# A hybrid decoder step: index keys of two samples at a time, late top-k rounds, page numbers in registers

## The edit

The index keys of two samples are transposed together (128 columns instead of 64), and the query blocks hold two samples, the second in the upper 64 partitions. The top-k rounds of the last prompt tile and of the decode samples move from the projection to the first 32 steps of the attention stage, and the number of rounds per unit depends on the column block. The page numbers of the first three pages of each sample are read once more behind the index pages and kept in registers; all later uses of these take the register.

```diff
--- before.py
+++ after.py
@@ -131,6 +131,8 @@
 
 def page_of(sp, s, b, n):
 
+    if (b, n) in s.pages:
+        return s.pages[b, n]
     return sp.value_load(s.ptab[0:1, NPAGE * b + n:NPAGE * b + n + 1], min_val=0, max_val=s.pool - 1)
 
 
@@ -226,6 +228,7 @@
 IDX_FROM = 12
 IDX_STEPS = [(t, h) for t in range(1, NT) for h in range(H)]
 TK_ROUNDS = TOPK // 8
+ROUNDS_AT = dict(qi=0, kw=0, ks=0, qs=1, vs=3, kd=0, qd=0, vd=3)
 
 
 def project(nc, io, s):
@@ -248,9 +251,9 @@
         score, score_s = [t for t in s.sel[1:]], s.sel_s
         zs = sb("zs", [NS, W])
 
-        pages_i = s.oT["d"][:].rearrange("p j t -> p (j t)")[:, 0:NS * NPAGE * DH].rearrange("p (b n d) -> p b n d", b=NS, n=NPAGE)
-        kTi = s.oT["s"][0:DH].rearrange("p j t -> p (j t)")[:, 0:2 * PAST].rearrange("p (a k) -> p a k", a=2)
-        qblk = sb("qblk", [DH, 72 * NS])
+        pages_i = s.oT["d"][:].rearrange("p j t -> p (j t)")[:, 0:NS * NPAGE * DH].rearrange("p (n b d) -> p n b d", b=NS, n=NPAGE)
+        kTi = s.oT["s"].rearrange("p j t -> p (j t)")[:, 0:2 * PAST].rearrange("p (a k) -> p a k", a=2)
+        qblk, newk = sb("qblk", [128, 80 * NS // 2]), sb("newk", [128, NS // 2])
         relu_s = sb("relu_s", [64, PAST + 1])
         wcol, wtmp, ew = sb("wcol", [64, 1]), sb("wtmp", [64, H]), sb("ew", [64, NS])
         z = [ps(f"z{n}", [128, W]) for n in range(3)]
@@ -258,9 +261,9 @@
         xs = [ps(f"xs{n}", [128, W]) for n in range(2)]
         ss = ps("ss", [64, PAST])
         (proj, z_free, squared, ms_ready, rs_ready, y_ready, turned, turn_out, pool_chain, chain, x_ready, x_free, relu_done, relu_used,
-         wi_ready, ptab_in, pages_in, kTi_ready, ss_ready, samp, blk0, zs_ready) = map(sem, (
+         wi_ready, ptab_in, pages_in, kTi_ready, ss_ready, samp, blk0, zs_ready, newk_ready) = map(sem, (
              "proj z_free squared ms_ready rs_ready y_ready turned turn_out pool_chain chain x_ready x_free relu_done "
-             "relu_used wi_ready ptab_in pages_in kTi_ready ss_ready samp blk0 zs_ready").split())
+             "relu_used wi_ready ptab_in pages_in kTi_ready ss_ready samp blk0 zs_ready newk_ready").split())
         stored = [sem(f"stored{n}") for n in range(4)]
         lams_in, lam_sum, lam_exp, q_stored = map(sem, "lams_in lam_sum lam_exp q_stored".split())
         lams = t0[:, 0:4 * DH].rearrange("p (n d) -> p n d", n=4)
@@ -289,7 +292,8 @@
             for b in range(NS):
                 for n in range(NPAGE):
                     page = page_of(sp, s, b, n)
-                    sp.dma_start(pages_i[:, b, n, :], io["cache_idx_k"][0, page]).then_inc(pages_in, 16)
+                    sp.dma_start(pages_i[:, n, b, :], io["cache_idx_k"][0, page]).then_inc(pages_in, 16)
+            s.pages = {(b, n): page_of(sp, s, b, n) for b in range(NS) for n in range(NPAGE) if n < 3}
             for u, (k, i) in enumerate(UNITS):
                 p = ROWS[i]
                 if k in STORED:
@@ -350,10 +354,10 @@
                 n_p = len(IDX_STEPS)
                 if 2 <= ne < n_p + 2:
                     pe.wait_ge(x_free, ne - 1)
-                elif n_p + 2 <= ne < n_p + NS + 2:
+                elif n_p + 2 <= ne < n_p + NS // 2 + 2:
                     pe.wait_ge(kTi_ready, ne - 1 - n_p)
-                elif ne >= n_p + NS + 2:
-                    pe.wait_ge(x_free, ne - 1 - NS)
+                elif ne >= n_p + NS // 2 + 2:
+                    pe.wait_ge(x_free, ne - 1 - NS // 2)
                 ne += 1
                 return xs[(ne - 1) % 2]
 
@@ -381,23 +385,25 @@
                                      kiT[r:r + 64, 0:128 * (t + 1)], start=True, stop=True).then_inc(x_ready, 1)
                 if u == SAMPLE_AT:
                     pe.wait_ge(pages_in, 16 * NS * NPAGE)
-                    pe.wait_ge(blk0, 2)
-                    for step in range(NS + 1):
-                        if step < NS:
+                    pe.wait_ge(blk0, 3)
+                    for step in range(NS // 2 + 1):
+                        if step < NS // 2:
                             bank = take_bank()
                             for n in range(NPAGE):
-                                last = nc.tensor.transpose(bank[0:DH, 128 * n:128 * n + 128], pages_i[:, step, n, :], s.ident[:])
+                                last = nc.tensor.transpose(bank[:, 128 * n:128 * n + 128],
+                                                           pages_i[:, n, 2 * step:2 * step + 2, :].rearrange("p b d -> p (b d)"), s.ident[:])
                             last.then_inc(x_ready, 1)
                         if step == 0:
                             continue
                         b = step - 1
                         pe.wait_ge(kTi_ready, b + 1)
-                        last = nc.tensor.matmul(ss[:], qblk[:, 64 * b:64 * b + 64], kTi[:, b % 2, :], start=b == 0, stop=b == NS - 1)
+                        last = nc.tensor.matmul(ss[:], qblk[:, 64 * b:64 * b + 64], kTi[:, b % 2, :], start=b == 0, stop=b == NS // 2 - 1)
                         last.then_inc(ss_ready, 1)
 
                     bank = take_bank()
-                    for b in range(NS):
-                        nc.tensor.matmul(bank[0:64, 0:1], qblk[:, 64 * b:64 * b + 64], kiTs[0:DH, b:b + 1], start=b == 0, stop=b == NS - 1)
+                    pe.wait_ge(newk_ready, 2)
+                    for b in range(NS // 2):
+                        nc.tensor.matmul(bank[0:64, 0:1], qblk[:, 64 * b:64 * b + 64], newk[:, b:b + 1], start=b == 0, stop=b == NS // 2 - 1)
                     pe.wait_ge(wi_ready, TILES)
                     nc.tensor.matmul(bank[0:64, 8:16], s.c[0:NS, C_E:C_ET], wi[0:NS, NT, :], start=True, stop=True).then_inc(x_ready, 1)
                 if u == SAMPLE_AT + 1:
@@ -440,16 +446,16 @@
                         ins = nc.scalar.copy(kiT[:, 128 * i:128 * i + 128] if i < NT else kiTs[:], bank[:, 0:p])
                     elif k == "qi" and i == NT:
                         act.wait_ge(blk0, 1)
-                        ins = nc.scalar.copy(qblk[:].rearrange("d (b c) -> d b c", c=72)[:, :, 0:H],
-                                             bank[0:DH, 0:NS * H].rearrange("d (h b) -> d b h", h=H))
-                        ins.then_inc(blk0, 1)
+                        for r in range(2):
+                            dst = qblk[64 * r:64 * r + 64].rearrange("d (b c) -> d b c", c=80)[:, :, 8 * r:8 * r + H]
+                            nc.scalar.copy(dst, bank[0:DH, 0:NS * H].rearrange("d (h b r) -> d r b h", h=H, r=2)[:, r]).then_inc(blk0, 1)
                     else:
                         dst = (qiT if k == "qi" else s.T[k])[:, :, 128 * i:128 * i + p]
                         ins = nc.scalar.copy(dst, bank[:, 0:NB * p].rearrange("f (j t) -> f j t", j=NB))
                     if not (k == "qi" and i == NT):
                         ins.then_inc(turn_out, 1)
                     else:
-                        act.wait_ge(blk0, 2)
+                        act.wait_ge(blk0, 3)
                         act.sem_inc(turn_out, 1)
                     nt += 1
                 for t, h in extras.get(u, ()):
@@ -461,13 +467,16 @@
                     nc.scalar.activation(relu[:, nx % 2, 0:n], xs[nx % 2][:, 0:n], ACT.Relu, scale=DH ** -0.5).then_inc(relu_done, 1)
                     nx += 1
                 if u == SAMPLE_AT:
-                    for b in range(NS):
+                    for r in range(2):
+                        nc.scalar.copy(newk[64 * r:64 * r + 64, :], kiTs[64 * r:64 * r + 64, :].rearrange("d (b r) -> d r b", r=2)[:, r]
+                                       ).then_inc(newk_ready, 1)
+                    for b in range(NS // 2):
                         act.wait_ge(x_ready, nx + 1)
                         if b >= 2:
                             act.wait_ge(ss_ready, b - 1)
-                        nc.scalar.copy(kTi[:, b % 2, :], xs[nx % 2][0:DH, :]).then_inc(kTi_ready, 1)
+                        nc.scalar.copy(kTi[:, b % 2, :], xs[nx % 2][:]).then_inc(kTi_ready, 1)
                         nx += 1
-                    act.wait_ge(ss_ready, NS)
+                    act.wait_ge(ss_ready, NS // 2)
                     nc.scalar.activation(relu_s[:, 0:PAST], ss[:], ACT.Relu, scale=DH ** -0.5).then_inc(samp, 1)
                     act.wait_ge(x_ready, nx + 1)
                     nc.scalar.activation(relu_s[:, PAST:PAST + 1], xs[nx % 2][0:64, 0:1], ACT.Relu, scale=DH ** -0.5).then_inc(samp, 1)
@@ -575,9 +584,8 @@
 
                 while rounds:
                     take8(rounds.pop(0))
-                for t in range(1, NT):
+                for t in range(1, NT - 1):
                     nc.vector.tensor_scalar(score[t - 1][:], score[t - 1][:], TAKEN, MASKED, ALU.not_equal, ALU.mult)
-                nc.vector.tensor_scalar(score_s[:], score_s[:], TAKEN, MASKED, ALU.not_equal, ALU.mult)
 
             for u in range(U + 1):
                 if u == 2:
@@ -607,10 +615,10 @@
                     dve.wait_ge(relu_used, nx + 1)
                     dve.sem_inc(x_free, 1)
```

(20 more changed lines are left out.)

## The program it belongs to

```python
def dsa_attention(q, k, v, q_idx, k_idx, w_idx, q_pos, k_sel):
    causal = jnp.arange(k.shape[1])[None, :] <= q_pos[:, None]
    dots = jnp.einsum('bqhd,bkd->bqhk', q_idx, k_idx).astype(jnp.float32) * (DH_IDX ** -0.5)
    score = jnp.einsum('bqhk,bqh->bqk', jax.nn.relu(dots), w_idx.astype(jnp.float32))
    score = jnp.where(causal[None], score, -jnp.inf)
    _, idx = lax.top_k(score, k_sel)
    ...
    s = jnp.einsum('bqhd,bqkhd->bhqk', q, k_g).astype(jnp.float32) * (DH_DSA ** -0.5)
    p = jax.nn.softmax(jnp.where(valid[:, None], s, -jnp.inf), axis=-1)
    return jnp.einsum('bhqk,bqkhd->bqhd', p.astype(v.dtype), v_g)
...
g = cache[page_table]          # every cache is read through the page table
```

## Baseline

| what | before |
|---|---|
| time, median of 3 | 1262.45 us (1260.73 to 1262.82) |
| the profiled execution's own time, and its span | 1255.35 us, 1253.5 us |
| busy in the span: TensorE, VectorE, ScalarE, GpSimd | 1071.0, 453.8, 234.3, 265.5 us |
| first projection product of ks; first score product of attention | 73.89 us, 315.30 us |
| one decode sample in the index step (start to start on TensorE) | 1.56 us |
| first product of the merging stage; experts' part of the chain of waits from | 519.07 us, 738.95 us |

### Its profile

One profiled execution on the slowest core, in us unless ns is written; L12 is line 12 of the kernel. 1 busy time (PEld: TensorE's weight loads), 2 busy tenths in 40 slices (PEclk: granted clock), 3 DMA queues, 4 the chain that ended last, 5 costly groups with the idle time before them and its releaser, 6 DMA issues. The chain is left out here.

```text
span 1253.5 us, 16478 instructions
## 1 busy us (share of the span) xinstructions
PE 1071.0 (85%) x6061; PEld 553.8 (44%) x6061; DVE 453.8 (36%) x1209; ACT 234.3 (19%) x506; POOL 265.5 (21%) x242
## 2 busy tenths in 40 slices
PE   4989999879998999988899969998778787777783
PEld 2544444434454555522256544554344444443342
DVE  3325984997464556312143423211111011111110
ACT  2102212110233333222004311111110111101100
POOL 1012200220454343200200012322222222221211
PEclk9989999999999999898999969999999999999998
DMA  5141122014565433669829449999999999999991
GB/s 180 32 143 37 66 93 76 35 68 150 187 215 162 162 102 110 239 214 332 253 88 383 170 146 402 401 394 392 406 409 405 399 401 403 402 404 403 408 389 47
DMA packets 77124, 304.17 MB, mean 243 GB/s; under 512 B 22402, under 2 KB 22402, under 8 KB 64754
## 3 DMA queue, kind: packets, MB, share of 16 engines
q1 hardware_dynamic: 61618, 273.47, 57.1%
q0 software_dynamic: 9824, 16.98, 4.8%
q10 hardware_dynamic: 5600, 12.65, 2.8%
HBM read 290.03 MB, written 29.66 MB: 255 GB/s over the span
## 5 line engine op out<-in xcount | busy, mean ns | idle before, releaser
L372 PE MATMUL p_z<-k_w,k_xT 128*128 128x512 f32 (+2 forms) x528 | 215.1, 564 | 5.1 <-DMA k_w<-in_w_in 4.6
L372 PEld LDWEIGHTS p_z<-k_w,k_xT 128*128 128x128 f32 (+1 forms) x528 | 95.4, 195 | 113.4 <-issue 107.7
L778 PE MATMUL a_G<-k_w,k_xT 128*128 128x512 f32 x256 | 126.3, 616 | 2.5 <-ACT k_x L836 2.5
L1923 DVE TENSOR_TENSOR e_den<-e_sig,e_G 128x256 f32<-128x256 f32 x32 | 13.5, 421 | 271.9 <-ACT e_sig L1828 268.7
L873 POOL TENSOR_TENSOR k_x<-k_x 128x512 f32<-128x512 f32 x64 | 80.4, 1270 | 111.2 <-DVE k_side L937 82.0
L1833 ACT ACTIVATE e_y<-e_Y,x_share 64x512 f32<-64x512 f32 x64 | 43.8, 684 | 319.1 <-PE e_Y L1736 318.7
L1954 POOL DMA_INDIRECT out_y_p<-e_y,x_table x32 | 45.1, 1408 | 195.4 <-ACT e_y L1833 159.4
L139 POOL DMA_INDIRECT k_rows<-token_rows,x_table x32 | 31.4, 981 | 190.5 <-PE e_TX L1718 165.9
L778 PEld LDWEIGHTS a_G<-k_w,k_xT 128*128 128x128 f32 x256 | 43.8, 191 | 47.1 <-issue 42.8
L1928 DVE TENSOR_TENSOR e_a<-e_den,e_U 128x256 f32<-128x256 f32 x32 | 13.5, 421 | 131.7 <-PE e_U L1724 131.7
L1127 PE MATMUL g_ring<-k_w,k_oT 128*128 128x512 f32 x128 | 60.5, 619 | 0.0
(11 more groups left out here) (342 smaller groups left out, 1483.5 us busy)
## 6 DMA issues: line engine op xcount, KB each, us to landing
k_w<-in_w_in SPq DMA_DIRECT2D x11, 2048.0 KB, 7.7
k_w<-in_w_gate SPq DMA_DIRECT2D x11, 2048.0 KB
k_w<-in_w_up SPq DMA_DIRECT2D x11, 2048.0 KB
k_xT<-in_w_down SPq DMA_DIRECT2D x11, 2048.0 KB
k_oT<-in_w_gate SPq DMA_DIRECT2D x11, 2048.0 KB
k_side<-in_w_up SPq DMA_DIRECT2D x11, 2048.0 KB
x_page<-in_w_down SPq DMA_DIRECT2D x11, 2048.0 KB
x_merged<-in_w_gate SPq DMA_DIRECT2D x10, 2048.0 KB
```

What stands on the lines that cost most here:

```text
L372: last = nc.tensor.matmul(z[u % 3][0:p, 0:WIDTH[k]], s.xT[:, j, 128 * i:128 * i + p], s.w[:, c % 2, j, 0:WIDTH[k]], start=j == 0, stop=j = ...
L778: last = nc.tensor.matmul(G[u % 2][:], s.xT[:, j, 128 * i:128 * i + 128], s.w[:, q % 2, j, :], start=j == 0, stop=j == KD - 1)
L1923: v.tensor_tensor(den[:], sig[:], G[j][:, 0:HW], ALU.mult).then_inc(chain, 1)
```

## Forecast, written ahead of the run

Every stage was taken to hand its delay on, with expert weights streaming only after merging. The sum was 1262.5 + 17 - 6.5 - 9 + 12 - 8, or 1268 us, range 1250 to 1283.

## On the chip

The edit cost 0.69% of the run time.

| | before | after |
|---|---|---|
| time, median of 9 runs each | 1260.70 us (1258.35 to 1266.21) | 1268.84 us (1265.97 to 1274.33) |
| profiled execution: own time, span | 1255.35, 1253.5 us | 1269.82, 1267.8 us |

The ratio after to before is 1.0069, with a 95% interval of 1.0046 to 1.0092: the change makes the kernel 8.7 us slower (0.0069 x 1260.7). The spans of the two profiled executions differ by more, 14.3 us, mostly because that of before is not one of the nine and lay 5.4 us under their median.

What follows compares the result with a forecast made beforehand.

Steps and rivals of the forecast that it cites:

- What is won or lost before the experts reaches the end whole: Whole kernel: until 739 us each stage hands its delay on; expert weights stream only after merging, filling the last 400 us.
- The reads, 24 x 0.7 us and 1 for the clock, +17: Projection, SyncE: 24 page-number reads delay the next weights by about 16 us, plus 1 at the low clock.
- way to the other side: Projection, SyncE: reads in a row overlap at 0.2 us each, dictionary costs 5 not 17, total 1256 us; faster: chance 0.30.
- Half the decode key steps, -6.5: Projection, TensorE: four of eight key steps go, 1.56 us each, with four small products: -6.5 us.
- Fewer rounds between the kd and qd units, -9: Projection: 12.5 us of TensorE waits for VectorE rounds shrink, about 1.4 us staying behind each short decode product; -9 with clock.
- Attention, +12: Attention: 32 added rounds, 47 us on VectorE; differential pairs need 6.2 us against 4.5 on TensorE, sparse near 5.2; +12.
- Merging, -8: Merging: TensorE waits for value pages; three of four page numbers are ready, transfers soon bound it; -8 us.

## Review

### Why the time came out 0.7% longer

**The main cause.** The change has three parts, and two of them cost more than they gave. First, 24 reads of page numbers were put in SyncE's program between the last index page and the next projection weights. They take 13.2 us there, and TensorE waits 17.23 us for these weights in place of 4.58. With the same reads put behind the issue of the weights and nothing else changed, the ratio to the kernel before fell from 1.0069 to 0.9981, by 11 us; the registers that they fill save some 6 us later. Second, 32 top-k rounds were moved from the projection to the first 32 steps of attention, where VectorE then sets the pace. With them put back the ratio fell from 1.0069 to 1.0011, by 7 us: the steps went from 104.3 to 83.2 us while the projection grew by 10.7. With both undone, taking the index keys of two samples at a time alone made the kernel faster, ratio 0.9956. These steps between ratios are uncertain by 3 to 4 us each.

**What the prediction said, step by step.** It forecast 1268 us, and 1268.84 was measured. The direction held and most terms of its sum came near, but not the one for attention, and the close hit of the total is in good part luck: the sum had +5.5 us on a base of 1262.5, the medians of nine runs differ by 8.1 on a base of 1260.7, and the two profiles, from which the terms below are read, by 14.3.

- *What is won or lost before the experts reaches the end whole.* Held: over all eight profiles the experts' part of the span lies between 514.1 and 516.2 us, while their start moves by 27 us. The part is 514 us long, not 400, and its first nine loads of weights leave from 650.08 us on, inside merging.
- *The reads, 24 x 0.7 us and 1 for the clock, +17.* Mis-sized: 13.1 us. (24 x 0.7 is 16.8, which the prediction wrote as 16.) The 0.7 was the page period of 1.11 us less the issue of 0.33, all of it put down to the read. In a row the reads took 0.55 us each. In merging the first eight pages leave in 5.5 us with six of their numbers in registers and in 8.0 to 8.2 us without, 0.4 us a read, so a page costs SyncE more than read and issue. The Trainium skill, page DMA: Bandwidth & Descriptors, section Latency and other measured facts, gives what it calls a `tensor_load` a floor of about 600 ns. If that is the instruction behind these reads, 24 of them are estimated at 14.4 us. The trace has 13.2, a little under that floor, and the measurement decides. The forecast's way to the other side, reads at 0.2 us each, did not occur.
- *Half the decode key steps, -6.5.* Held: the step went from 14.2 to 8.0 us, -6.2. Unforeseen were 1.7 us more from the product behind it, which ran at a granted clock of 1.00 and took 7.13 us, against 0.81 and 8.83 us before.
- *Fewer rounds between the kd and qd units, -9.* Held, a little small: -11.8 between the two profiles, of which -10.7 are the rounds, by the run that put them back. The waits behind the two short decode products stayed at 2.01 us each, where 1.4 was said.
- *Attention, +12.* This is the step that failed: +23.9 in the profiles. The forecast had differential pairs bound by VectorE and sparse pairs at 5.2 us on both engines, and so gave the sparse pairs nothing. The 5.2 fits TensorE, whose busy time over the eight sparse pairs of the first two tiles was 41.95 us before, 5.24 a pair. What was wrong is VectorE's side: over these pairs it was busy for 24.0 us before, 3.0 a pair, and for 49.8 after, 6.2 a pair, one more than the forecast gave it. The pairs took 45.2 us before (330.24 to 351.20 and 371.46 to 395.71) and 57.2 after (329.92 to 357.81 and 384.02 to 413.35), +12.0. The differential pairs grew by 11.9, which is what the term had forecast for the whole. A part of the growth is no cost of the rounds: with the rounds left out and all else kept, the 32 steps took 85.1 us in place of 80.4, 3.0 more in the first three pairs (granted clock 0.72 over 11.5 us) and 1.65 in the last (0.76). So 19.2 us go with the rounds and 4.7 with a low clock that comes without them.
- *Merging, -8.* Right in size over all eight profiles, though the first two showed only -4.2: without registers the stage took 219.9, 225.9 and 221.7 us, with them 215.7, 213.0, 215.0, 219.7 and 213.5, a mean difference of 7.1. The two groups nearly touch (219.7 and 219.9), so the size is rough.

With the measured terms the profiles' sum is 13.1 - 7.5 - 11.8 + 23.9 - 4.2 + 0.8, or 14.3 us, all of the difference in span.

**What stays open.** Why attention starts at a low clock in six of the eight profiles, and at full clock in the kernel before and with the two samples at a time alone, was not tried. TensorE is idle for 3.2 us ahead of it in all of them, so the length of that wait does not tell them apart. Neither do the rounds: with them back in the projection it starts at full clock without the registers and at a low one with them. How much of the 19.2 us comes from the lower clock of the longer stage (0.88 over the first four sparse pairs, 1.00 before) and how much from VectorE's work itself is open too.

### What to carry to other kernels

An issuing engine is a queue in program order: look at which load stands behind the instructions that you add. Filling registers 0.5 us at a time is cheap behind an urgent load and cost nearly its full length ahead of it (12.65 us more wait for 13.24 us of reads). Free time of an engine, summed over a window, is not room for as much work: where it stands between two halves of a hand-over (scores, maxima, next scores), it must be counted pair by pair, for every kind of pair, with all that the engine does in it. And a change of several parts should be timed in parts; here one of three was worth 5.5 us and the other two hid it, and the registers, filled at a later place, brought the time from 1250.24 to 1245.37 us.

### What the runs showed of the hardware

A row of reads from a table on SyncE took 0.55 us each (13.24 us for 24), and a load behind them in its program left that much later. An index step of two samples on 128 partitions took 1.59 us, one of a single sample on 64 partitions 1.56. A top-k round over 128 partitions of 512 scores took VectorE 1.51 us. With the same attention code, the first gate instructions of the stage took 1.98 us in some kernels and 3.78 us in others behind the same idle time of 3.2 us, which fits the two levels of 2.4 and 1.2 GHz, and where no rounds stood in the stage the low level cost the first three pairs 2.8 to 3.0 us. What decides between them was not found.
